# Decays of the four linear-attention heads: two rounds of 256 columns against one of 512

## The edit

The gate matmuls of both pairs go to the two halves of bank 1, and each operation of the decays except the bias, the scan and a part of the products covers both pairs, 512 columns. The four exponentials are written to the places of the factors, and the products are done in place. `T2` and `T3` are new tiles, so the three arguments don't share a buffer. The decays have six steps, with a projection step behind each. The factors of all heads are announced together. Cut to its core:

```diff
+            hy.T2 = sb([128, 512], F, ph)
+            hy.T3 = sb([128, 512], F, ph)
...
-        hy.ONE, hy.B, hy.T1, hy.T2, hy.E1, hy.E2 = (BIAS[:, k, :] for k in range(6))
+        hy.ONE = BIAS[:, 0, :]
+        hy.B, hy.T1 = (BIAS[:, 1 + 2 * k:3 + 2 * k, :].rearrange("p n s -> p (n s)") for k in range(2))
+        hy.DX1, hy.DX2, hy.DQ, hy.DK = (BIAS[:, 6 + 2 * k:8 + 2 * k, :] for k in range(4))
...
-        def now_and_then(fill, steps):
-
-            for n in itertools.count():
-                if n in steps:
-                    next(fill, None)
-                yield
...
# TensorE
                 def decays():
+                    claim(1)
+                    q.wait_ge(s_tq, GLA_T * layer + 1)
+                    q.wait_ge(s_gu, 16 * (layer + 1))
                     for p in range(2):
-                        claim(1)
-                        q.wait_ge(s_tq, GLA_T * layer + 1)
-                        q.wait_ge(s_gu, 16 * (layer + 1))
-                        mm(banks[1][:, 0:256], hy.GW[:, 128 * p:128 * p + 128], hy.GL[:, :]).then_inc(s_gz, 1)
-                        rel[1] = [(s_gb, 2 * layer + p + 1)]
-                        for _ in range(6):
-                            yield
+                        t = mm(banks[1][:, 256 * p:256 * p + 256], hy.GW[:, 128 * p:128 * p + 128], hy.GL[:, :])
+                    t.then_inc(s_gz, 1)
+                    rel[1] = [(s_gb, 2 * layer + 2)]
+                    for _ in range(6):
+                        yield
...
-                    q.wait_ge(s_gx, 2 * layer + p + 1)
+                    q.wait_ge(s_gx, layer + 1)
...
# ScalarE
-                    for p in range(2):
-                        n = 2 * layer + p
-                        yield
-                        q.wait_ge(s_gl, n + 1)
-                        e.activation(hy.T1[:, :], hy.T1[:, :], ACT.Exp).then_inc(s_act, 1)
-                        q.wait_ge(s_act, own.up())
-                        e.activation(hy.T1[:, :], hy.T1[:, :], ACT.Ln, bias=1.0).then_inc(s_dl, 1)
-                        yield
-                        yield
-                        q.wait_ge(s_gd, 3 * n + 1)
-                        e.activation(hy.E1[:, :], hy.T1[:, :], ACT.Exp, scale=1.0 / 16).then_inc(s_de, 1)
-                        yield
-                        q.wait_ge(s_gd, 3 * n + 2)
-                        e.activation(hy.E2[:, :], hy.T2[:, :], ACT.Exp, scale=1.0 / 16).then_inc(s_de, 1)
-                        yield
-                        q.wait_ge(s_gd, 3 * n + 3)
-                        e.activation(hy.E1[:, :], hy.T1[:, :], ACT.Exp, scale=1.0 / 16).then_inc(s_de, 1)
-                        e.activation(hy.E2[:, :], hy.T1[:, :], ACT.Exp, scale=-1.0 / 16).then_inc(s_de, 1)
+                    def flat(a):
+                        return a.rearrange("p n s -> p (n s)")
+
+                    q.wait_ge(s_gl, layer + 1)
+                    e.activation(hy.T1, hy.T1, ACT.Exp).then_inc(s_act, 1)
+                    q.wait_ge(s_act, own.up())
+                    e.activation(hy.T1, hy.T1, ACT.Ln, bias=1.0).then_inc(s_dl, 1)
+                    yield
+                    yield
+                    q.wait_ge(s_gd, 3 * layer + 1)
+                    e.activation(flat(hy.DX1), hy.T1, ACT.Exp, scale=1.0 / 16).then_inc(s_de, 1)
+                    q.wait_ge(s_gd, 3 * layer + 2)
+                    e.activation(flat(hy.DX2), hy.T2[:, :], ACT.Exp, scale=1.0 / 16).then_inc(s_de, 1)
+                    q.wait_ge(s_gd, 3 * layer + 3)
+                    e.activation(flat(hy.DQ), hy.T3[:, :], ACT.Exp, scale=1.0 / 16).then_inc(s_de, 1)
+                    e.activation(flat(hy.DK), hy.T3[:, :], ACT.Exp, scale=-1.0 / 16).then_inc(s_de, 1)
+                    for _ in range(4):
                         yield
...
# VectorE
+                    B, T1, T2, T3 = hy.B, hy.T1, hy.T2[:, :], hy.T3[:, :]
+
+                    def apart(a, n):
+                        return a.rearrange("p (n t) -> p n t", n=n)
+
+                    def at_of(first, n):
+                        return B[:, first:512:512 // n].unsqueeze(2).to_broadcast([128, n, 512 // n])
+
                     e.memset(hy.ONE, 1.0).then_inc(s_dve, 1)
                     own.up()
+                    q.wait_ge(s_gz, layer + 1)
                     for p in range(2):
-                        n = 2 * layer + p
-                        B, T1, T2, E1, E2 = hy.B, hy.T1, hy.T2, hy.E1, hy.E2
-
-                        def v4(a):
-                            return a.rearrange("p (c t) -> p c t", c=2)
-
-                        o = V_GB + 2 * layer + p
-                        q.wait_ge(s_gz, n + 1)
-                        after_own()
-                        e.tensor_scalar(B, banks[1][:, 0:256], VEC[:, o:o + 1], None, ALU.add).then_inc(s_gb, 1)
-                        yield
-                        q.wait_ge(s_gb, n + 1)
-                        stt(T1, B, -1.0, B, ALU.mult, ALU.min).then_inc(s_gl, 1)
-                        yield
-                        q.wait_ge(s_dl, n + 1)
-                        stt(T1, B, 0.0, T1, ALU.min, ALU.subtract).then_inc(s_dve, 1)
+                        o, c = V_GB + 2 * layer + p, slice(256 * p, 256 * p + 256)
+                        e.tensor_scalar(B[:, c], banks[1][:, c], VEC[:, o:o + 1], None, ALU.add).then_inc(s_gb, 1)
+                    q.wait_ge(s_gb, 2 * layer + 2)
+                    stt(T1, B, -1.0, B, ALU.mult, ALU.min).then_inc(s_gl, 1)
+                    yield
+                    q.wait_ge(s_dl, layer + 1)
+                    stt(T1, B, 0.0, T1, ALU.min, ALU.subtract).then_inc(s_dve, 1)
+                    own.up()
+                    after_own()
+                    for p in range(2):
+                        c = slice(256 * p, 256 * p + 256)
+                        e.tensor_tensor_scan(B[:, c], hy.ONE, T1[:, c], 0.0, ALU.mult, ALU.add).then_inc(s_dve, 1)
+                        own.up()
+                    after_own()
+                    for n, (t, first, parts) in enumerate(((T1, 127, 2), (T2, 63, 4))):
+                        tt(apart(t, parts), apart(B, parts), at_of(first, parts), ALU.subtract).then_inc(s_dve, 1)
                         own.up()
                         after_own()
-                        e.tensor_tensor_scan(B, hy.ONE, T1, 0.0, ALU.mult, ALU.add).then_inc(s_dve, 1)
-                        own.up()
-                        yield
-                        after_own()
-                        e.tensor_scalar(T1, B, B[:, 127:128], None, ALU.subtract).then_inc(s_dve, 1)
-                        own.up()
-                        after_own()
-                        stt(T1, T1, -1.0, T1, ALU.mult, ALU.min).then_inc(s_gd, 1)
-                        q.wait_ge(s_de, 4 * n + 1)
-                        q.wait_ge(s_tq, GLA_T * layer + GLA_T)
-                        tt(hy.X1[p][:, 0:128], E1[:, 0:128], hy.GK[:, p, 0:128], ALU.mult)
-                        tt(hy.X1[p][:, 128:256], E1[:, 128:256], hy.GQ[:, p, 128:256], ALU.mult)
-                        yield
-                        tt(v4(T2), v4(B), B[:, 63:192:128].unsqueeze(2).to_broadcast([128, 2, 128]),
-                           ALU.subtract).then_inc(s_dve, 1)
-                        own.up()
-                        after_own()
-                        stt(T2, T2, -1.0, T2, ALU.mult, ALU.min).then_inc(s_gd, 1)
-                        q.wait_ge(s_de, 4 * n + 2)
-                        tt(v4(hy.X2[p])[:, :, 0:64], v4(E2)[:, :, 0:64], v4(hy.GK[:, p, :])[:, :, 0:64], ALU.mult)
-                        tt(v4(hy.X2[p])[:, :, 64:128], v4(E2)[:, :, 64:128], v4(hy.GQ[:, p, :])[:, :, 64:128], ALU.mult)
-                        yield
-                        tt(T1.rearrange("p (c t) -> p c t", c=4), B.rearrange("p (c t) -> p c t", c=4),
-                           B[:, 31:256:64].unsqueeze(2).to_broadcast([128, 4, 64]), ALU.subtract).then_inc(s_dve, 1)
-                        own.up()
-                        after_own()
-                        e.tensor_scalar(T1, T1, 1280.0, -1280.0, ALU.min, ALU.max).then_inc(s_gd, 1)
-                        q.wait_ge(s_de, 4 * n + 3)
-                        tt(hy.QD[p], E1, hy.GQ[:, p, :], ALU.mult)
-                        q.wait_ge(s_de, 4 * n + 4)
-                        tt(hy.KD[p], E2, hy.GK[:, p, :], ALU.mult).then_inc(s_gx, 1)
+                        stt(t, t, -1.0, t, ALU.mult, ALU.min).then_inc(s_gd, 1)
+                    tt(apart(T3, 8), apart(B, 8), at_of(31, 8), ALU.subtract).then_inc(s_dve, 1)
+                    own.up()
+                    after_own()
+                    e.tensor_scalar(T3, T3, 1280.0, -1280.0, ALU.min, ALU.max).then_inc(s_gd, 1)
+                    yield
+                    q.wait_ge(s_tq, GLA_T * layer + GLA_T)
+                    q.wait_ge(s_de, 4 * layer + 1)
+                    x = hy.DX1
+                    for c, by in ((slice(0, 128), hy.GK), (slice(128, 256), hy.GQ)):
+                        tt(x[:, :, c], x[:, :, c], by[:, :, c], ALU.mult)
```

(12 more changed lines are left out.)

## The computation

```python
z = g_low @ gla_w_gate_up + gla_b_gate            # (256 tokens, 4 heads x 64)
log_alpha = jax.nn.log_sigmoid(z) / 16
# per chunk of 64 tokens:
b = jnp.cumsum(gc, axis=-2)
diff = b[:, :, :, None, :] - b[:, :, None, :, :]
decay = jnp.exp(jnp.where(causal, diff, -jnp.inf))
attn = jnp.einsum('bhtk,bhsk,bhtsk->bhts', qc, kc, decay)
```

## The kernel as it stood

| | |
|---|---|
| time, median of 3 runs | 1444.56 us (1444.23 to 1444.99) |
| profiled execution, its own time | 1445.19 us |
| its span | 1443.5 us |
| TensorE matmul busy | 1331.0 us (92%) |
| VectorE busy | 976.1 us (68%) |
| ScalarE busy | 658.0 us (46%) |
| chain of waits that ended last | TensorE 70%, VectorE 14%, ScalarE 8%, issue 4%, DMA 2% |
| mean granted clock of TensorE | 0.965 |

### One profiled run, no edit

One profiled execution on the slowest core, in us unless ns is written; L12 is line 12 of the kernel. 1 busy time (PEld: TensorE's weight loads), 2 busy tenths in 40 slices (PEclk: granted clock), 3 DMA queues, 4 the chain that ended last, 5 costly groups with the idle time before them and its releaser, 6 DMA issues.

```text
span 1443.5 us, 24843 instructions
## 1 busy us (share of the span) xinstructions
PE 1331.0 (92%) x10456; PEld 1273.3 (88%) x10456; DVE 976.1 (68%) x1648; ACT 658.0 (46%) x1016; POOL 23.1 (2%) x48
## 2 busy tenths in 40 slices
PE   2899799999998999999999889999999898999996
PEld 1788599999987888999998779999999797899996
DVE  5567969996577678766467476776557755776644
ACT  1434245454444445554345454544435355554432
POOL 0000000000000000000000000000000000000000
PEclk9878799999999999999999999999999899999998
DMA  9936436876636644553544323454464232355451
GB/s 381 320 131 263 176 117 227 298 266 229 220 146 223 227 180 138 185 204 122 187 176 161 117 88 117 152 201 175 143 211 169 101 111 100 132 205 185 141 181 50
DMA packets 41195, 258.24 MB, mean 179 GB/s; under 512 B 4587, under 2 KB 6795, under 8 KB 16508
## 3 DMA queue, kind: packets, MB, share of 16 engines
q1 hardware_dynamic: 34320, 211.53, 41.0%
q0 software_dynamic: 5856, 42.21, 7.9%
q10 hardware_dynamic: 908, 2.91, 0.5%
HBM read 255.29 MB, written 1.08 MB: 178 GB/s over the span
## 4 chain that ended last, share of the span: by engine, by line
PE 70%; DVE 14%; ACT 8%; issue 4%; DMA 2%; SPq 0%; DVEq 0%; ACTq 0%
PE bank L597 21%; PE bank L598 20%; PE bank L599 20%; PE bank L602 7%; DVE t L1615 7%; ACT t L1166 3%; DVE t L1618 3%; DVE t L1645 2%; DMA t<-wall 2%; ACT t L1175 2%; ACT t L1314 1%; DVE t L1908 1%; PE bank L848 1%; PE bank L818 1%; DVE t L1923 1%
## 5 line engine op out<-in xcount | busy, mean ns | idle before, releaser
L597 PE MATMUL bank<-t 128*128 128x256 f32 (+3 forms) x2864 | 820.8, 287 | 23.0 <-DVE t L1615 13.1
L599 PE MATMUL bank<-t 128*128 128x256 f32 (+3 forms) x2864 | 812.3, 284 | 0.0
L598 PE MATMUL bank<-t 128*128 128x256 f32 (+3 forms) x2864 | 811.7, 283 | 0.0
L1615 DVE TENSOR_TENSOR t<-t 128x2048 fp32r<-128x2048 f32 (+10 forms) x589 | 588.9, 1013 | 293.1 <-ACT t L1166 230.4
L597 PEld LDWEIGHTS bank<-t 128*128 128x128 f32 x2864 | 545.2, 190 | 29.9 <-issue 14.8
L598 PEld LDWEIGHTS bank<-t 128*128 128x128 f32 x2864 | 546.3, 191 | 0.9
L599 PEld LDWEIGHTS bank<-t 128*128 128x128 f32 x2864 | 545.1, 190 | 0.4
L1166 ACT ACTIVATE t<-t 128x2048 fp32r<-128x2048 f32 (+3 forms) x213 | 365.3, 1716 | 92.0 <-PE bank L599 83.7
L602 PE MATMUL bank<-t 128*128 128x256 f32 (+8 forms) x1658 | 264.8, 324 | 61.3 <-DMA t<-consts 24.4
L602 PEld LDWEIGHTS bank<-t 128*128 128x128 f32 (+2 forms) x1658 | 210.8, 195 | 94.6 <-DMA t<-consts 24.4
L1175 ACT ACTIVATE t<-t 128x256 fp32r<-128x256 f32 (+1 forms) x138 | 61.6, 446 | 228.1 <-DVE t L1615 130.3
(11 more groups left out here) (85 smaller groups left out, 282.4 us busy)
## 6 DMA issues: line engine op xcount, KB each, us to landing
t<-wall SPq DMA_DIRECT2D x150, 1024.0 KB, 4.9
t<-wall SPq DMA_DIRECT2D x64, 704.0 KB, 4.1
t<-wall POOLq DMA_DIRECT2D x40, 1024.0 KB, 5.5
t<-wall SPq DMA_DIRECT2D x6, 512.0 KB, 3.8
t<-scratch SPq DMA_DIRECT2D x1, 2048.0 KB, 10.5
t<-wall SPq DMA_DIRECT2D x2, 576.0 KB, 3.9
t<-xin ACTq DMA_DIRECT2D x1, 1024.0 KB, 9.5
out<-t SPq DMA_DIRECT2D x1, 1024.0 KB, 3.9
```

Source lines behind the costliest of these rows:

```text
L597: e.matmul(out, lh, rh, start=first, stop=False, skip_group_check=True)
L598: e.matmul(out, lh, rl, start=False, stop=False, skip_group_check=True)
L599: return e.matmul(out, ll, rh, start=False, stop=last, skip_group_check=True)
L1615: return e.tensor_tensor(out, a, b, op)
```

## Measured

The kernel now needs 1.0% less time.

The changed kernel takes 1429.67 us (median of 4 runs, 1427.52 to 1432.65) against 1444.78 us (1444.23 to 1445.67). The ratio is 0.9896, with a 95% interval of 0.988 to 0.9912: 1.0% faster, some 15 us. The profiled execution took 1430.32 us, and its span is 1428.6 us. TensorE's busy time is 1326.1 us (93%), VectorE's 972.0 us, ScalarE's 656.2 us, the mean granted clock 0.969. The number of matmuls is the same, 10,456.

The account below looks back on a forecast made before the run. TensorE was taken to bound the kernel, kept waiting in the decays; 5.5 us of idle time and 2 us of clock per layer, 15 us together, gave 1444.6 - 15 = 1429.6 us; predicted 1430 us, 8 in 10 between 1423 and 1438.

Parts of the forecast that it names:

- The longer wait: TensorE's longest wait per layer, in the decays, for VectorE's rope product that frees bank 2, at 801.72 us in layer 0.
- 5.5 us of idle time: TensorE's idle time in the stage of the decays: 5.5 us less credited per layer.
- the new wait: A wait of about 1 us arising earlier, since the first rope product stands behind the whole chain of subtractions.
- The clock term: Granted clock lowered by idle time in the decays: estimated cost 2 to 3 us per layer, 2 us credited per layer.
- the rope product that frees the bank: VectorE's rope product that frees bank 2, in layer 0: forecast at about 796 us instead of 802.
- the factors ready near 789 us: The decays' factors: forecast ready near 789 us, before the heads' weights need them.
- The bound: Most that could be won from TensorE's 15.7 us idle in the decays plus the lowered clock: about 21 us.
- The step on the order of the work: In the decays, the change lets the rope products come one projection step earlier; no separate size given.
- Instruction width: VectorE's operations of 512 columns should take about 0.65 us, between 0.42 us for 256 and 2.29 us for 2,048.

## Review

### Why the prediction was right, and where it wasn't

**The main cause.** TensorE, which bounds the kernel, waits less in the stage of the decays (from the gates' matmuls to the first scores of the attention), because VectorE and ScalarE hold each other up less there. Before, TensorE waited twice in each layer. The longer wait (6.24 and 4.66 us) was for VectorE's rope product, the multiplication that turns queries or keys and frees a bank for the projections. The other (2.40 us) was for ScalarE's copy out of a bank, which stood behind the logarithm of the second round; for that logarithm's input ScalarE had waited 2.69 us for VectorE. The forecast counted this wait but named only the longer one's cause. TensorE's idle time in the two stages fell from 15.7 to 4.9 us, and the stages became 16.6 us shorter. About two thirds come from the inside of a round: with two rounds kept and only the products put behind all three subtractions, so that exponentials are computed while VectorE subtracts, the kernel took 1435.03 us against 1445.38 us (ratio 0.993, 0.9911 to 0.995). The rest comes from joining the rounds: one round with the projection steps in the old order gave the ratio 0.9902, and the whole change 0.9896.

**The time.** I forecast 1430 us and 1429.67 us were measured. The sum was 5.5 us of idle time and 2 us of clock per layer, 15 us in all. Measured in the profiled stages, the idle time fell by 10.8 us (11 forecast). The busy time of the same matmuls fell by 5.8 us (4 forecast). That makes 16.6 us, of which 14.9 us arrived in the span: 1.7 us were lost in stretches where the programs are the same, which is within what runs of one kernel differ (the four of the changed kernel span 5.1 us).

That the total came out to 0.3 us is partly luck. Of the 7.85 us of waits per layer my 5.5 us leave 2.35: about 1 us for the new wait, so some 1.35 us of the old ones. Measured, nothing of the old ones is left, and the new wait is 2.4 us: two errors of about 1.4 us per layer cancel. The clock term was 1.8 us too low in sum, and the 1.7 us lost elsewhere made up for it.

**The times on the way.** I had the rope product that frees the bank at about 796 us; it came at 797.98 us, and in the new order TensorE didn't wait for it. I had the factors ready near 789 us; VectorE's block with the products ended at 782.68 + 7.89 = 790.6 us, before they were needed, as forecast. The stage began 0.8 us later than before, which is part of both.

**The bound.** I put at most 21 us on all waits and their clock. With the first rope product also moved ahead of the subtractions, the kernel took 1422.93 us, ratio 0.9849 to before, a gain of 22 us, with about 1 us of wait left in each stage. The bound was a little low, because I had put the clock at 2 to 3 us per layer. Measured against the stages of that kernel (45.7 us, of which 44.7 us are work, at a granted clock of 1.00), the lowered clock cost 47.65 - 44.7 = 2.9 us in layer 0 and 49.47 - 44.7 = 4.7 us in layer 1 before the change; with the 15.7 us of waits that is 23.3 us.

**The step on the order of the work was wrong.** I wrote that the change lets the rope products that free the bank come one projection step earlier. In the program they come one step later, behind the first head's weights instead of before them; they are earlier in time, because the decays are done sooner. And the order is worth nothing that is clear of the noise: two rounds with the new order took 1446.09 us (ratio 1.0002), one round with the old order 1430.71 us (ratio 0.9902).

**The new wait was undersized.** I expected about 1 us, since the first rope product stands behind the whole chain of subtractions. It was 2.45 and 2.42 us. The mechanism is as I said: with that product ahead of the subtractions both waits went, and the time fell from 1429.67 to 1422.93 us. In layer 0 TensorE came to the bank at 782.82 - 2.45 = 780.4 us, and VectorE had read it at 782.34 + 0.42 = 782.8 us. The forecast gives neither time, so which of the two it had wrong stays open.

**Instruction width.** I had estimated 0.65 us for 512 columns, between 0.42 us for 256 and 2.29 us for 2,048; the straight line between these two gives 0.69 us, which is what was measured. VectorE's busy time in a stage fell by 2.1 us, from 34.79 to 32.69 us, "hardly", as I had said. With every wide operation issued as two of 256 columns the kernel still took 1431.53 us (ratio 0.9902). So the cheaper instructions are at most a small part of the gain. The Trainium skill, "Perfetto Trace Analysis", section "Optimizing Scalar/DVE Operations", puts the fixed cost of an instruction at some 60 ns on VectorE. The trace agrees roughly: two of 256 columns take 0.76 us, one of 512 takes 0.69, so the second instruction costs 0.07 us.

**Which half counts.** Before the experiments I held that the second round with its wait for a logarithm weighs more than the stops for exponentials. Six stops of 0.48 us are only 2.9 us per layer. Yet taking them out shortened VectorE's way from the gates to the rope product by 29.4 - 24.8 = 4.6 us, and TensorE's waits in the stage from 8.6 to 4.3 us. On VectorE the waits that ScalarE ends between these two points sum to 7.55 us before and 3.48 us in two rounds with the products behind the subtractions: besides the exponentials, 0.96 us before the split of a weight tile is gone too. ScalarE began its part of that split 15.8 us after the start of the stage before, behind the exponentials that waited for VectorE, and 10.8 us after it in this kernel. Joining the rounds saved another 24.8 - 23.3 = 1.5 us of that way with the order held, and TensorE's wait fell from 4.33 to 2.45 us. That wait is no longer for the second rope product but for the first, which one long round puts later.

### What to carry to other kernels

When two engines hand data back and forth in a chain, look first at whether the consumer can do the next independent step before it asks for the answer; separate buffers for the arguments, with the products behind all subtractions, gave about two thirds of this gain, at the same instruction width. The price is that everything queued behind the longer block on that engine comes later. Look in the trace for what another engine needs from it, and place that inside the block: here the first rope product moved ahead of the subtractions took the kernel from 1429.67 to 1422.93 us.

### What was not expected of the hardware

The same short wait of TensorE lowered its clock once and not another time. These are windows of the changed kernel around its two waits, layer 1 and then layer 0 (length; busy time of TensorE, its weight loads, VectorE, ScalarE and GpSimd; granted clock; DMA share and GB/s):

```profile
1118.00:1120.00 2.00, 0.56 (x4) 0.56 (x5) 1.69 (x5) 1.71 (x4) 0.00 (x0) 1.00 0.00 0
1120.00:1122.00 2.00, 2.00 (x19) 2.00 (x18) 1.82 (x2) 1.97 (x2) 0.00 (x0) 1.00 0.02 4
...
782.00:784.00 2.00, 1.18 (x7) 1.18 (x8) 1.86 (x5) 2.00 (x5) 0.00 (x0) 0.84 0.00 0
784.00:786.00 2.00, 2.00 (x12) 2.00 (x11) 2.00 (x2) 1.35 (x1) 0.00 (x0) 0.50 0.00 0
```

After 2.42 us without work the clock stayed at its upper level (1.00, 2.4 GHz), and 19 matmuls started in 2 us. After 2.45 us it fell to the lower one (0.50, 1.2 GHz), with 12 in 2 us; TensorE had been at work again for about 0.6 us when its matmuls, 0.12 us apart until then, began to start 0.21 us apart. The work between the wait and the end of the stage was the same; the stage's busy time was 44.92 us in one layer and 46.40 us in the other. So 1.5 us hung on which case fell. The length of the wait doesn't decide it: in one round with the old order of the projection steps both waits were 2.45 us, and again only layer 0 fell:

```profile
784.00:786.00 2.00, 2.00 (x11) 2.00 (x10) 2.00 (x3) 1.19 (x1) 0.00 (x0) 0.50 0.00 0
...
1120.00:1122.00 2.00, 2.00 (x19) 2.00 (x18) 1.83 (x2) 1.95 (x2) 0.00 (x0) 1.00 0.01 4
```

The Trainium skill, "TensorE: Matmul & The Clock Gate", section "What's actually happening", says that the point at which the clock changes varies between runs, because the chip's own watch over the activity isn't tied to the kernel. Waits of the same length with either outcome agree with it, but no run here tests it.
